# Two of the four blocks of c in a gated-convolution layer as split, token-stationary products instead of native weight tiles

## What was changed

In the groups 1 and 2, c no longer comes as native tiles. Its weights are stored and loaded as wide pieces (the same bytes), each piece is split into high and low halves like gate and b, and TensorE makes three products of 512 columns for each of the 16 tiles of the depth (high by high, low by high, high by low) with x1 of all 72 tokens as the stationary side. The result has the tokens on the partitions: ScalarE copies it from PSUM to SBUF and four transposes in the next stage bring it into the form that the native tiles gave, in the same bank. For this, x1 is split for all 72 tokens: its high half for 72, beside a low half of the own tokens, and a second low half for 72 in three pieces of freed memory. The conv's product is written in place to make room.

```diff
 C, U = range(STAGES)
 W_OUT1 = W_IN1 + STAGES * (D // WIDE)
-W_END = W_OUT1 + D // WIDE
+WIDE_C = (1, 2)
+W_C = W_OUT1 + D // WIDE
+W_END = W_C + len(WIDE_C)
 LAST = D // WIDE - 1
 LAST_ORDER = (("w", GATE, 0), ("n", C, 0), ("w", GATE, 1), ("n", U, 0), ("f", 8, 0), ("w", GATE, 2), ("n", C, 1), ("f", 9, 0),
...
 
 
+def c_block(j):
+
+    return W_C + WIDE_C.index(j)
+
+
+def natives_of(stage, i):
+
+    j, kind = divmod(stage, STAGES)
+    return ("wide", c_block(j), i) if kind == C and j in WIDE_C else ("n", stage, i)
+
...
-            order += [("wide", W_IN1 + stage, i), ("n", stage, i)]
+            order += [("wide", W_IN1 + stage, i), natives_of(stage, i)]
             if kind == B and j > 0:
                 order.append(("wide", *rows_of(GROUP * (j - 1) + i)))
...
 SPLIT_OF = {half: n for n, half in enumerate(SPLIT)}
-NATIVES = [what for what in layer1_order() if what[0] == "n"]
+NATIVES = [("n", STAGES * WIDE_C[what[1] - W_C] + C, what[2]) if what[0] == "wide" else what
+           for what in layer1_order() if what[0] == "n" or what[1] >= W_C]
...
-            f = sb("f", [P, GROUP, BLOCKS, BLOCK], F32, layer1)
+            x1_both = sb("x1_split", [P, KT, OWN + Q], F32R, layer1)
             x1g = sb("x1_gained", [P, KT, Q], F32, layer1)
...
+            x1_lo_a = sb("x1_low_a", [P, LOW_A, Q], F32R, second)
+            sb("slots", [P, 2 * ZS + PIECE - 2 * HEADS * Q - 2 * WIDE - LOW_A * Q], F32, second)
+            x1_lo_b = sb("x1_low_b", [P, LOW_B, Q], F32R, second)
+            sb("slots_end", [P, ZS - PIECE - LOW_B * Q], F32, second)
             cs = sb("c_scaled", [P, GROUP, Q], F32, second)
             cu = sb("cu", [P, GROUP, BLOCKS, SPAN], F32, second)
+            x1_lo_c = sb("x1_low_c", [P, KT - LOW_A - LOW_B, Q], F32R, second)
         sb("weighed", [P, 3 * ZS + HEADS * Q + D])
         ps = ctx.enter_context(nc.psum_tensor("ps", [P, 8, 512], F32))
...
+
+        def x1_low_tiles(kt0, kt1):
+
+            for home, at in ((x1_lo_a, 0), (x1_lo_b, LOW_A), (x1_lo_c, LOW_A + LOW_B)):
+                if at <= kt0 < at + home.shape[1]:
+                    return home[:, kt0 - at:kt1 - at, :]
 
...
-                nc.scalar.copy(x1_both[:, tiles, 0:OWN], x1g[:, tiles, 0:OWN]).then_inc(x1_hi, 1)
+                nc.scalar.copy(x1_both[:, tiles, OWN:OWN + Q], x1g[:, tiles, :]).then_inc(x1_hi, 1)
 
             def move_low(n):
...
                 nc.scalar.copy((sq1, gate1)[m % 2][0:OWN, :], ps[OWN:2 * OWN, BANKS_OUT1[m], :]).then_inc(low_moved, 1)
+
+            def c_move(j):
+
+                act.wait_ge(w_used, SPLIT_OF[c_block(j), HALVES - 1] + 1)
+                wait(act, bg_t, j)
+                nc.scalar.copy(bg[0:Q, :], ps[0:Q, BANKS_NATIVE[C], :]).then_inc(c_copied, 1)
 
...
 
                         if i == 1:
                             move_low(STAGES * j + stage)
+                        if i == 1 and stage == GATE and j in WIDE_C:
+                            c_move(j)
                         if i == 3 and stage == C:
                             c_copy(j)
...
                         if stage == GATE and j > 0 and i % 2 == 1:
                             piece_high(*rows_of(GROUP * (j - 1) + i // 2))
+                        if stage == B and j + 1 in WIDE_C and i % 2 == 1:
+                            piece_high(c_block(j + 1), i // 2)
             gate, b = W_IN1 + STAGES * LAST + GATE, W_IN1 + STAGES * LAST + B
...
                 dve.wait_ge(x1_hi, m + 1)
-                nc.vector.tensor_tensor(x1_both[:, tiles, OWN:2 * OWN], x1g[:, tiles, 0:OWN],
-                                        x1_both[:, tiles, 0:OWN].bitcast(F32), ALU.subtract).then_inc(x1_lo, 1)
+                for kt0, kt1 in ((GROUP * m, LOW_A), (LOW_A, GROUP * (m + 1))) if GROUP * m < LOW_A < GROUP * (m + 1) else ((GROUP * m, GROUP * (m + 1)),):
+                    nc.vector.tensor_tensor(x1_low_tiles(kt0, kt1), x1g[:, kt0:kt1, :],
+                                            x1_both[:, kt0:kt1, OWN:OWN + Q].bitcast(F32), ALU.subtract)
+                nc.vector.tensor_tensor(x1_both[:, tiles, 0:OWN], x1g[:, tiles, 0:OWN],
+                                        x1_both[:, tiles, OWN:2 * OWN].bitcast(F32), ALU.subtract).then_inc(x1_lo, 1)
...
 
                 wait(dve, *((bg_ready, j) if kind == GATE else (bg_t, j)))
+                if kind == B and j in WIDE_C:
+                    dve.wait_ge(n_done, GROUP * (STAGES * j + C + 1))
                 to = gate1 if kind == GATE else bg
...
                         if stage == GATE and j > 0 and i % 2 == 1:
                             piece_low(*rows_of(GROUP * (j - 1) + i // 2))
+                        if stage == B and j + 1 in WIDE_C and i % 2 == 1:
+                            piece_low(c_block(j + 1), i // 2)
             gate, b = W_IN1 + STAGES * LAST + GATE, W_IN1 + STAGES * LAST + B
...
                 wait(pe, conv_steps, CONV_OPS * j)
                 transposes(BANK_BGT, bg, bg_t, OWN)
+
+            def c_wide(j, i):
+
+                if i == 0:
+                    wait(pe, cs_ready, j)
+                for part in range(2 * i, 2 * i + 2):
+                    n = SPLIT_OF[c_block(j), part]
+                    pe.wait_ge(w_lo, n + 1)
+                    for k in range(PART_KT):
+                        kt = PART_KT * part + k
+                        high, low = x1_both[:, kt, OWN:OWN + Q], x1_low_tiles(kt, kt + 1)[:, 0, :]
+                        products, rest = (a[:, ENTRY[n], WIDE * k:WIDE * (k + 1)] for a in (wh, wl))
+                        last = three(ps[0:Q, BANKS_NATIVE[C], :], high, low, products, rest, start=kt == 0, stop=kt == KT - 1)
+                    last.then_inc(w_used, 1)
+
+            def c_transposed(j):
+
+                pe.wait_ge(c_copied, WIDE_C.index(j) + 1)
+                for i in range(GROUP):
+                    nc.tensor.transpose(ps[:, BANKS_NATIVE[C], Q * i:Q * (i + 1)], bg[0:Q, P * i:P * (i + 1)],
+                                        ident[0:Q, 0:Q]).then_inc(n_done, 1)
 
...
                         pe.wait_ge(x1_ready, D // WIDE)
                         transposes(BANKS_X1T[-1], x1[:, D - WIDE:D], x1_t)
-                    if stage > 0 and i % 2 == 1:
+                    if kind == U and j in WIDE_C and i == 1:
+                        c_transposed(j)
+                    if kind == C and j in WIDE_C and i % 2 == 1:
+                        c_wide(j, i // 2)
+                    elif stage > 0 and i % 2 == 1:
                         native(stage, i // 2)
...
             + [kind[j:j + 1] for j in range(D // WIDE) for kind in (gate, b)]
-            + [rows(np.asarray(inputs["sc_w_out"])[0])]),
+            + [rows(np.asarray(inputs["sc_w_out"])[0])] + [c_wide[j:j + 1] for j in WIDE_C]),
```

More of the change, by code:

```diff
@@ L97 @@
 SCRATCH = 256
+LOW_A, LOW_B = 5, 3
 CONV_OPS = 3 * GROUP + 1
@@ L236, in trunk @@
         with ExitStack() as layer1:
-            x1_both = sb("x1_split", [P, KT, 2 * OWN], F32R, layer1)
-            f = sb("f", [P, GROUP, BLOCKS, BLOCK], F32, layer1)
+            x1_both = sb("x1_split", [P, KT, OWN + Q], F32R, layer1)
             x1g = sb("x1_gained", [P, KT, Q], F32, layer1)
@@ L282, in trunk @@
             y_raw = sb("y_raw", [P, HEADS, Q], F32, projecting)
+            sb("between", [P, 2 * ZS - 3 * HEADS * Q - PIECE], F32, projecting)
             last_a = sb("last_a", [P, PIECE], F32, projecting)
-            sb("between", [P, 2 * ZS - 3 * HEADS * Q - PIECE], F32, projecting)
             last_u = sb("last_u", [P, PIECE], F32, projecting)
@@ L292, in trunk @@
             gate1 = sb("gate1", [P, WIDE], F32, second)
-            sb("slots", [P, 3 * ZS - 2 * HEADS * Q - 2 * WIDE], F32, second)
+            f = cv
+            x1_lo_a = sb("x1_low_a", [P, LOW_A, Q], F32R, second)
+            sb("slots", [P, 2 * ZS + PIECE - 2 * HEADS * Q - 2 * WIDE - LOW_A * Q], F32, second)
+            x1_lo_b = sb("x1_low_b", [P, LOW_B, Q], F32R, second)
+            sb("slots_end", [P, ZS - PIECE - LOW_B * Q], F32, second)
             cs = sb("c_scaled", [P, GROUP, Q], F32, second)
             cu = sb("cu", [P, GROUP, BLOCKS, SPAN], F32, second)
+            x1_lo_c = sb("x1_low_c", [P, KT - LOW_A - LOW_B, Q], F32R, second)
         sb("weighed", [P, 3 * ZS + HEADS * Q + D])
@@ L325, in trunk @@
         n_done, c_ready, rs_diag, rs_spread, rs_copied = (sem(n) for n in ("n_done", "c_ready", "rs_diag", "rs_spread", "rs_copied"))
-        low_moved, low_added, out_ready = sem("low_moved"), sem("low_added"), sem("out_ready")
+        c_copied, low_moved, low_added, out_ready = sem("c_copied"), sem("low_moved"), sem("low_added"), sem("out_ready")
         low_ready, low_in = sem("low_ready"), sem("low_in")
         block = ctx.enter_context(nc.Block())
+        def x1_low_tiles(kt0, kt1):
+            for home, at in ((x1_lo_a, 0), (x1_lo_b, LOW_A), (x1_lo_c, LOW_A + LOW_B)):
+                if at <= kt0 < at + home.shape[1]:
+                    return home[:, kt0 - at:kt1 - at, :]
```

(4 more changed lines are left out.)

## What the kernel has to compute

```python
# layer 0: stick-breaking attention
q, k, v, gate = split(rmsnorm(x, g0) @ sb_w_in, 4)
x = x + (attention(q, k, v) * silu(gate)) @ sb_w_out
# layer 1: short gated convolution
b, c, u, gate = split(rmsnorm(x, g1) @ sc_w_in, 4)     # 2048 x 8192
y = causal_conv(c * u, conv_w, width 3) + conv_b       # per channel
x = x + (b * y * silu(gate)) @ sc_w_out                # 2048 x 2048
```

## The kernel as it stood

| | |
|---|---|
| median of 3 runs | 631.38 us (630.98 to 631.54) |
| profiled execution | 631.01 us, span 629.3 us on the slowest core (627.5 to 629.3) |
| TensorE busy | 615.7 us (98%), weight loads 550.9 us (88%) |
| VectorE, ScalarE busy | 338.3 us (54%), 292.3 us (46%) |
| DMA | 178.65 MB, mean 284 GB/s |
| DMA share and rate, 400 to 420, 500 to 520, 580 to 600 us | 1.00 and 342 GB/s, 1.01 and 348 GB/s, 1.00 and 323 GB/s |
| VectorE busy of 20 us, 400 to 420, 460 to 480 us | 18.71 us, 10.98 us |
| ScalarE's idle time before a split, ended by a DMA, 560 us to the end | 1.7 us once (late ring), 1.4 us once (ring) |
| granted TensorE clock from 340 us on | 1.00 |

### Profiler output for the unedited kernel

The page is one execution under the profiler, slowest core; times in us unless marked ns, Lnnn a source line. Parts: engine busy times, 40 slices in busy tenths (PEclk is TensorE's granted clock), DMA queues, the critical chain, the costliest instruction groups (busy, mean ns, idle before and its releaser), DMA issues.

```text
span 629.3 us, 10163 instructions; the slowest of 8 cores (627.5 to 629.3 us)
## 1 busy us (share of the span) xinstructions
PE 615.7 (98%) x4374; PEld 550.9 (88%) x4374; DVE 338.3 (54%) x455; ACT 292.3 (46%) x356; POOL 1.2 (0%) x9
## 2 busy tenths in 40 slices
PE   7999999999999999999999999999999999999996
PEld 5656999999999999999999965669999899998893
DVE  3788433346444342222222378993475685686766
ACT  4665325545447252122222268782443654554644
POOL 0000000000000000000000000000000000000000
PEclk8899999999999999999999999999999999999999
DMA  8999999769609943998568999999999999999991
GB/s 243 336 341 340 332 310 314 205 179 294 227 7 296 331 176 135 274 334 274 202 234 260 296 322 330 339 341 342 344 341 334 326 348 336 345 337 332 328 329 47
DMA packets 30991, 178.65 MB, mean 284 GB/s; under 512 B 3228, under 2 KB 7452, under 8 KB 10780
## 3 DMA queue, kind: packets, MB, share of 16 engines
q1 hardware_dynamic: 30032, 175.19, 84.5%
q10 hardware_dynamic: 916, 2.83, 1.6%
HBM read 177.48 MB, written 0.52 MB: 283 GB/s over the span
## 4 chain that ended last, share of the span: by engine, by line
PE 81%; DVE 7%; DMA 7%; ACT 3%; issue 1%; SPq 0%; DVEq 0%; ACTq 0%
PE ps L1176 18%; PE ps L1410 13%; PE ps L1366 10%; PE ps L1304 10%; PE ps L1285 9%; PE ps L1381 8%; PE ps L1189 6%; DMA late_ring<-w_wide 6%; DVE w_low L354 4%; PE ps L1202 2%; PE ps L1332 2%; PE ps L1320 1%; DMA ring<-w_wide 1%; ACT w_high L481 1%; PE ps L1224 1%
## 5 line engine op out<-in xcount | busy, mean ns | idle before, releaser
L354 DVE TENSOR_TENSOR w_low<-ring,w_high 128x1024 fp32r<-128x1024 f32 x102 | 121.1, 1219 | 89.1 <-ACT w_high L481 89.0
L481 ACT CAST w_high<-ring 128x1024 fp32r<-128x1024 f32 x102 | 103.7, 1046 | 96.0 <-PE ps L1176 55.8
L354 DVE TENSOR_TENSOR w_low<-late_ring,w_high 128x1024 fp32r<-128x1024 f32 x60 | 71.3, 1219 | 22.4 <-ACT w_high L481 22.4
L1304 PE MATMUL ps<-qp,x_halves 128*128 128x288 f32 (+2 forms) x528 | 78.3, 297 | 0.0
L481 ACT CAST w_high<-late_ring 128x1024 fp32r<-128x1024 f32 x60 | 60.3, 1044 | 30.9 <-PE ps L1189 17.1
L1381 PEld LDWEIGHTS ps<-u,ring 128*128 128x128 f32 x512 | 68.8, 191 | 3.0
L1304 PEld LDWEIGHTS ps<-qp,x_halves 128*128 128x128 f32 x528 | 69.1, 190 | 0.1
L1381 PE MATMUL ps<-u,ring 128*128 128x72 f32 x512 | 67.0, 266 | 0.0
L1366 PE MATMUL ps<-a,x_split 128*128 128x288 f32 x480 | 66.4, 295 | 0.0
L1366 PEld LDWEIGHTS ps<-a,x_split 128*128 128x128 f32 x480 | 65.5, 188 | 0.8
L798 DVE SCALAR_TENSOR_TENSOR qp<-ps,prm,qp 128x360 fp32r<-128x360 f32 (+1 forms) x48 | 29.6, 617 | 63.8 <-ACT qp L508 63.7
(11 more groups left out here) (144 smaller groups left out, 696.0 us busy)
## 6 DMA issues: line engine op xcount, KB each, us to landing
ring<-w_wide SPq DMA_DIRECT2D x51, 1024.0 KB, 15.5
late_ring<-w_wide SPq DMA_DIRECT2D x29, 1024.0 KB, 15.3
ring<-w_k SPq DMA_DIRECT2D x16, 1024.0 KB, 14.2
ring<-w_v SPq DMA_DIRECT2D x16, 1024.0 KB, 9.1
late_ring<-w_n SPq DMA_DIRECT2D x14, 1024.0 KB, 13.3
ring<-w_n SPq DMA_DIRECT2D x13, 1024.0 KB, 16.2
ring<-w_g SPq DMA_DIRECT2D x8, 1024.0 KB, 8.3
x_raw<-x_k SPq DMA_DIRECT2D x16, 256.0 KB, 9.1
```

The lines of the kernel that those rows point to most:

```text
L354: return engine.tensor_tensor(wl[:, ENTRY[n], :], raw_part(w, i), wh[:, ENTRY[n], :].bitcast(F32), ALU.subtract)
L481: nc.scalar.copy(wh[:, ENTRY[n], :], raw_part(w, i)).then_inc(w_hi, 1)
L1304: last = nc.tensor.matmul(by_head(z_bank(t, h0, h1, bank, c0), h1 - h0), x, q[:, h0:h1, Q - SEEN[t]:Q], start=kt == 0 and product == 0 and ...
```

## Expected

TensorE paces layer 1's middle, but the full transfer queue was taken to hold the end: 0 from transfers, 0 from TensorE, a few tenths of noise gave 631.4 us, range 629.5 to 634.4.

## Measured

The edit hardly moved the run time (+0.13%).

The changed kernel takes 632.18 us in the median of 22 runs, against 631.23 us of the kernel before in as many: a ratio of 1.0013 (95% interval 1.0007 to 1.0019), 0.95 us slower. Ratios, the medians of the experiments and the spans over several runs leave disturbed runs out. That is within 0.2%, and clear of the noise.

A forecast was written before the change was run, and what follows sets the result against it.

The forecast's parts named there:

- the nothing that was summed: Whole kernel: 0 from the transfers, 0 from TensorE, a few tenths of noise; within 0.2% given 0.50.
- TensorE's arithmetic: Groups 1 and 2: four tiles (14.1 us) go, 48 products (11.1) and four transposes (0.4) come, saving 2.6 us per group.
- 1 to 2 us saved per group: Stage of gate and c, groups 1 and 2: VectorE's 23.5 us falls to about 20 by a lead, against 22.2 now.
- a head start of three or four of the stage's 16 half pieces: VectorE, stages with wide c: halves split ahead bring about 23.5 us of work to about 20 us.
- priced too high: VectorE, stages with wide c: 16 splits at 1.22 us each were counted as 19.5 us.
- a saving would not reach the end: Kernel's end: same bytes, queue never short of work, piece of 607.63 can't land earlier, so little of TensorE's saving arrives.
- 2.4 us of delay upstream is hidden: Last tile: done by about 612.8 us, taken by VectorE at 615.20, so about 2.4 us of delay is hidden.

## Looking back

### Why the prediction came out as it did, and which of its steps failed

**Main cause.** The kernel became 0.95 us slower (ratio 1.0013) because TensorE reaches the last group 1.4 us, and its last piece of b 1.5 us, later than before: 602.75 against 601.25 us. That this delay is enough was shown alone: the kernel before with seven more native products in groups 1 and 2, and nothing else, had its last piece at 602.72 us and took 632.21 us, with cores' spans of 629.55 us in the mean, against 632.18 and 629.66 us for the changed kernel. Over the kernel before that ran beside it (630.75 us) that is 1.46 us, a ratio of 1.0026 (1.0015 to 1.0038). With x1 split for all 72 tokens and c left as native tiles, TensorE was 0.8 us late at the last piece, 0.5 of it before groups 1 and 2; the wide c of the two groups makes the other 0.7 us, and it saved nothing that could have paid for either.

**The number and the side.** Forecast were 631.4 us and no change by over 0.2%; 632.18 us is within the range and within 0.2%, though it is a small loss clear of noise and not the nothing that was summed. That it is so near is in part luck: two steps, the saving per group and the hidden delay, failed, and the delay happened to be small.

**TensorE's arithmetic was right.** Forecast was that TensorE alone saves 2.6 us per group. With the splits of c cut to a sixteenth and all else kept, the stage fell from 22.1 to 19.8 us, 2.3 us.

**The step that failed: "1 to 2 us saved per group".** Measured: 0.1 us less in the stage of group 1 and 0.1 more in that of group 2, and 0.4 more in each stage behind them. VectorE's work in the stage (splits, the steps of the conv, the reads) fills it: it is busy 20.8 of 22.1 us, where it was busy 12.4 of 22.2 before, and the chain of waits is on VectorE from 464 to 481 us. The forecast counted a head start of three or four of the stage's 16 half pieces, split before it begins. Four were indeed split or being split by then, but the next stage can't begin until VectorE has read the gate's sums out of the one bank that both stages use, and that read is queued behind two splits for the next stage, so 14 splits fell between the two starts; TensorE waited 1.0 us for the read. (VectorE also stood idle for 1.3 us, waiting for ScalarE's high halves. Its splits had been priced too high: in a row they start every 1.13 to 1.14 us, so 16 take 18.2 and not 19.5 us.) Putting the read first took 1.05 us from the stage and gave 0.9 us back in the next one, where TensorE then waited 0.6 us for the low half of f, the gated result of the conv, behind the same splits: it is VectorE's sum of work that counts. The Trainium skill, "VectorE: DVE Perf Modes", section "The TRN2 errata — SBUF-src ops pay a fixed extra latency per instruction", gives a float32 tensor_tensor add of N columns as (N + 151)/0.96 ns, which as an estimate is 1224 ns for 1024 columns; the record of one split here, a subtraction of that shape, lasts 1218 to 1222 ns in the mean, so it agrees.

**The forecast that a saving would not reach the end held.** With three of 16 native products left out of c's tiles in both groups, TensorE was 4.5 us ahead at the last piece and the time was 631.47 us (ratio 1.0001): ScalarE of the slowest core waited 14.0 us for transfers from 540 us on. The queue ran at a share of about 1.00 and 323 to 348 GB/s in every stretch of layer 1 that was read before 600 us, in the kernel before and in the changed one. The Trainium skill, "HBM Reference", section "Specifications (TRN2)", puts a core's share of the memory's bandwidth at about 358 GB/s when both cores of a pair stream; the trace stays a little below that.

**The second step that failed: "2.4 us of delay upstream is hidden".** The 2.4 us were read off one core, the slowest, whose end hung on a late transfer. The chain of the fastest core of the kernel before runs through no transfer: it ends at 627.5 us and TensorE paced it. Three of the eight cores in all ended so. A delay of TensorE by 1.5 us with nothing else changed moved the mean span by 1.46 us. In the changed kernel the fastest core moved by 1.5 us (627.5 to 629.0), the mean by 1.2 and the slowest, which is what is timed, by 1.0. What TensorE adds to the time was taken as zero and measured 0.95 us.

**What stays open.** With c's splits cut down, the changed kernel took 632.38 us, 0.9 more than the kernel before with three of 16 products left out of c's tiles, though both had TensorE well ahead; its late piece landed at 608.0 us in the median of the cores, against 606.6. No run tells why. With the eight native pieces of the last group loaded by half as well, 4 MB fewer, the time fell to 628.93 us, the late piece landed 3 us sooner and not the 12 that were counted on; that goes with a rate of 283 to 295 GB/s instead of about 336, but that the shorter rows cause it wasn't tried by itself. Nor does a run tell why, with x1 split for 72 tokens and c native, TensorE loses 0.3 us more in the stages after the first.

### What to carry to other kernels

When products are moved from native float32 to a split form, add up the engine that does the splitting over the whole stage, reads and conv and all, and compare that with the stage: here 8 more splits on VectorE, one every 1.13 us, took what TensorE gained. Where transfers and the matrix engine run level, a saving gains nothing (4.5 us gave 0) and a delay costs most of itself (1.5 us cost 0.95 to 1.5), so first find out core by core which of the two ends each core.

### What the runs showed of the hardware that was not expected

While eight pieces were loaded by half, with rows of 4 KB instead of 8, the queue stayed full and moved less: with each native piece of the last group cut to its first half, 560 to 600 us moved 283 to 295 GB/s at a share of 0.97 to 0.98, where whole pieces moved 333 to 337 in the same stretch of the other runs. And the more cores end on a late transfer, the further the cores lie apart: slowest and fastest core of a run differed by 1.2 us in the changed kernel (two of eight chains through a late transfer), 2.0 in the kernel before (five of eight), 2.95 with c's splits cut down (eight of eight) and 3.1 with three of 16 products left out of c's native tiles (eight of eight), in the median of the runs.
